# A weight stream issued from two engines instead of one

### What is the reference?

```python
D_MODEL = 2048; SEQ = 512; D_FF = 4 * D_MODEL; CONV_WIDTH = 31      # all float32

mod = silu(c) @ ada_w + ada_b                       # six vectors: shift, scale, gate, twice
h = rms_norm(x, norm1_g) * (1 + scale1) + shift1
u = h @ w_in + b_in; a, gt = split(u, 2); u = a * sigmoid(gt)
u = causal_depthwise_conv(u, w_dw, width=31) + b_dw
x = x + gate1 * (silu(layer_norm(u)) @ w_out + b_out)
h = rms_norm(x, norm2_g) * (1 + scale2) + shift2
x = x + gate2 * (square(relu(h @ w1)) @ w2)
return rms_norm(x, final_g)
```

### What was edited?

The odd units, apart from the last four units of the stream, are no longer issued by SP but by GpSimd, which waits for the same use of unit - 7 ahead of each. The semaphores of landing are 14 instead of 7, so that a semaphore belongs to a slot and an issuing engine. The transfers' bytes, the slots and the order of use stay.

```diff
-        raw_in = [sem(f"raw_in{i}") for i in range(SLOTS)]
+        raw_in = [sem(f"raw_in{i}") for i in range(2 * SLOTS)]
...
         def wait_unit(eng, unit):
-            eng.wait_ge(raw_in[unit % SLOTS], 16 * (unit // SLOTS + 1))
+            eng.wait_ge(raw_in[unit % (2 * SLOTS)], 16 * (unit // (2 * SLOTS) + 1))
...
             for unit in range(NU):
+                if unit % 2 and unit < NU - TAIL_UNITS:
+                    continue
                 if unit >= SLOTS:
                     wait_used(sp, unit - SLOTS)
                 if unit < NU - TAIL_UNITS:
-                    sp.dma_start(slot(unit), stream[unit]).then_inc(raw_in[unit % SLOTS], 16)
+                    sp.dma_start(slot(unit), stream[unit]).then_inc(raw_in[unit % (2 * SLOTS)], 16)
...
             pool.affine_select(out=ident[:], in_=ident[:], compare_op=ALU.not_equal, fill=1.0, base=0,
                                pattern=[[-1, P]], channel_multiplier=1).then_inc(ident_set, 1)
+            for unit in range(1, NU - TAIL_UNITS, 2):
+                if unit >= SLOTS:
+                    wait_used(pool, unit - SLOTS)
+                pool.dma_start(slot(unit), stream[unit]).then_inc(raw_in[unit % (2 * SLOTS)], 16)
```

### Where does the old version spend its time?

One profiled execution on the slowest core, in us unless ns is written; L12 is line 12 of the kernel. 1 busy time (PEld: TensorE's weight loads), 2 busy tenths in 40 slices (PEclk: granted clock), 3 DMA queues, 4 the chain that ended last, 5 costly groups with the idle time before them and its releaser, 6 DMA issues.

```text
span 860.6 us, 5427 instructions; the slowest of 8 cores (852.1 to 860.6 us)
## 1 busy us (share of the span) xinstructions
PE 540.7 (63%) x1800; PEld 304.2 (35%) x1800; DVE 642.6 (75%) x974; ACT 325.6 (38%) x367; POOL 0.7 (0%) x6
## 2 busy tenths in 40 slices
PE   6000059878983444558778888777777777777722
PEld 4000023333431111113456555454444555544511
DVE  0976726899889995445388888786777777777888
ACT  3211100000001400000367776666666575767522
POOL 0000000000000000000000000000000000000000
PEclk9999999999997687679799999999999989999955
DMA  8999999999999999999999999999999999999992
GB/s 265 334 340 341 342 336 339 342 343 339 341 342 342 343 340 342 347 337 349 345 342 345 337 345 343 339 345 342 345 342 341 338 340 341 343 344 340 344 343 100
DMA packets 21197, 287.25 MB, mean 334 GB/s; under 512 B 2353, under 2 KB 2737, under 8 KB 3377
## 3 DMA queue, kind: packets, MB, share of 16 engines
q1 hardware_dynamic: 21170, 286.92, 97.7%
HBM read 286.38 MB, written 0.52 MB: 333 GB/s over the span
## 4 chain that ended last, share of the span: by engine, by line
DMA 59%; DVE 24%; PE 8%; ACT 5%; issue 4%; SPq 1%; DVEq 0%; ACTq 0%
DMA raw<-stream 59%; DVE wlo L681 9%; PE ps L233 8%; DVE raw L572 7%; DVE conv L619 5%; ACT whi L406 4%; SPq L221 0%; ACT relu L515 0%; DVE x L722 0%; DVE h L695 0%; DVE conv L616 0%; DVE u L603 0%; DVE normed L689 0%; DVE centred L646 0%; DVE centred L641 0%
## 5 line engine op out<-in xcount | busy, mean ns | idle before, releaser
L681 DVE TENSOR_TENSOR wlo<-raw,whi 128x2048 fp32r<-128x2048 f32 x128 | 288.1, 2287 | 80.4 <-ACT whi L406 80.0
L406 ACT ACTIVATE whi<-raw 128x2048 fp32r<-128x2048 f32 x128 | 239.4, 1906 | 97.1 <-DMA raw<-stream 93.9
L572 DVE SCALAR_TENSOR_TENSOR raw<-raw,cs 128x2048 f32<-128x2048 f32 (+1 forms) x98 | 216.1, 2243 | 65.2 <-DMA raw<-stream 65.0
L233 PE MATMUL ps<-raw,h 128*94 128x512 f32 x256 | 123.3, 635 | 114.2 <-DMA raw<-stream 114.2
L233 PEld LDWEIGHTS ps<-raw,h 128*94 128x94 f32 x256 | 42.8, 173 | 184.0 <-issue 176.8
L233 PE MATMUL ps<-raw,z 128*64 128x512 f32 x128 | 71.0, 711 | 56.0 <-DMA raw<-stream 49.5
L233 PE MATMUL ps<-wlo,hid 128*128 128x512 f32 x256 | 77.6, 426 | 37.3 <-DVE wlo L681 35.7
L233 PE MATMUL ps<-wlo,h 128*128 128x512 f32 x256 | 78.4, 429 | 26.7 <-DVE wlo L681 24.3
L619 DVE SCALAR_TENSOR_TENSOR conv<-u,pr,conv 128x64 f32<-128x64 f32 x480 | 94.7, 274 | 0.0
L233 PE MATMUL ps<-whi,h 128*128 128x512 f32 x256 | 74.0, 412 | 15.1 <-ACT whi L406 8.8
L233 PE MATMUL ps<-whi,hid 128*128 128x512 f32 x256 | 74.0, 412 | 10.8 <-ACT whi L406 10.3
(11 more groups left out here) (74 smaller groups left out, 241.0 us busy)
## 6 DMA issues: line engine op xcount, KB each, us to landing
raw<-stream SPq DMA_DIRECT2D x132, 2048.0 KB, 36.0
raw<-stream SPq DMA_DIRECT2D x7, 1024.0 KB, 33.3
xh<-x SPq DMA_DIRECT2D x1, 752.0 KB, 6.0
raw<-stream SPq DMA_DIRECT2D x1, 512.0 KB, 33.6
raw<-stream SPq DMA_DIRECT2D x2, 256.0 KB, 27.0
out<-normed SPq DMA_DIRECT2D x2, 192.0 KB, 1.9
pr<-par SPq DMA_DIRECT2D x1, 383.0 KB, 7.5
out<-normed SPq DMA_DIRECT2D x1, 128.0 KB, 1.7
```

The source lines that it names most:

```text
L233: return pe.matmul(to, stationary, moving, start=first, stop=last, skip_group_check=True)
L406: act.activation(whi[:, p % WS, :], slot(unit)[:, lo:lo + PIECE], ACT.Copy).then_inc(whi_done, 1)
L572: dve.scalar_tensor_tensor(source, source, 1.0, cs[:, at:at + n], ALU.mult, ALU.mult, accum_out=mod[:, column:column + 1]).then_inc(ada_us ...
L681: dve.tensor_tensor(wlo[:, p % WS, :], slot(unit)[:, lo:lo + PIECE], whi[:, p % WS, :].bitcast(F32), ALU.subtract).then_inc(wlo_done, 1)
```

### How long did it take before?

| | |
|---|---|
| time, median of 3 runs | 860.28 us (859.82 to 860.66) |
| span of the profiled execution, slowest core | 860.6 us (cores: 852.1 to 860.6) |
| busy: TensorE, VectorE, ScalarE, GpSimd | 63%, 75%, 38%, 0% |
| DMA packets of SP's queue, share of 16 engines | 97.7% |
| moved | 287.25 MB, mean 334 GB/s |
| transfers of 2 MB, issue to landing | 132, median 36.0 us |

### What was expected?

The prediction took the stream of weights, at DMA share 1.00 and 342 GB/s, to bound the kernel. About nothing in the body plus 4 us at the end made 860.3 + 4 = 864 us, range 846 to 880.

### What happened to the run time?

Run time went up by 1.1%.

The changed kernel takes 870.62 us (865.88 to 871.43, four runs) against 860.05 us (859.62 to 860.66): a ratio of 1.011, with an interval of 1.0085 to 1.0136. It is slower by about 10 us. The profiled execution's slowest core took 868.7 us, against 860.6 us before.

The account below looks back on a forecast made before the run.

Parts of the forecast that it names:

- Slower, and 864 us with a range of 846 to 880: Whole kernel: 860.3 us plus 4 us at the end; chances slower 0.50, within 0.2% 0.20, faster 0.30.
- An even unit and the odd one beside it land near each other: Stream of weights: two queues share the engines, so units land in pairs instead of one every 6.1 us.
- In the body the bytes set the pace and this nets to about nothing; six units are outstanding either way: Body of the stream: the changed landing order costs about nothing, as the DMA share is already 1.00.
- The last odd unit, on GpSimd's queue, lands up to 6 us late, and 4 us of it are on the path: End of the stream: sharing engines with SP's units 130 and 132 delays this unit 0 to 6 us; 4 us taken.
- GpSimd's issues are not on the path: Issuing: half of SP's 0.33 us issues move to GpSimd; none lies on the path, so no time is gained.
- The way to the other side: Whole stream: a second queue fills small gaps, 349 GB/s instead of 342, 16 us less, 849 us; chance of faster 0.30.

### Why was the prediction right in its direction and wrong in its steps?

The main cause: with two queues sharing the DMA engines, units land in pairs and their last parts lag, and the convolution stage starts 11.5 us later (TensorE's first matmul on its weights at 127.7 us instead of 116.2). VectorE has no slack there to win that back, and the slots that the transfers wait for near 300 us are VectorE's to free. There the ring's slots are held by units that wait for VectorE or have nearly landed, GpSimd waits 26.5 us for one slot, and the DMA runs dry: from 230 to 330 us the slowest core moved 315 GB/s instead of 342, worth 7.9 us of the 8.1 us between the two profiled executions. Over all eight cores it is 6.3 us of 8.3 us.

The test of it: the same change with VectorE's convolution shortened to 17 of 31 taps started the stage as late, had no dry stretch (DMA share 1.00 from 280 to 330 us) and took 0.9982 of the time of the kernel before (0.9953 to 1.0010), where the full change took 1.0033 (1.0009 to 1.0058) on that chip. That shows what makes the stretch dry. It does not show that every microsecond of the loss is made there: the short convolution was not run with SP alone, and in that run a longer end (3 to 4 us) and a faster stream (about 3 us) nearly cancel. With GpSimd issuing odd units only up to unit 39, and SP the rest in order, the dry stretch came back and the mean span of the eight cores grew by 2.3 us, with the full change on that chip by 1.8 us.

- Slower, and 864 us with a range of 846 to 880: 870.62 us was measured, 10.6 us more than before where 4 us were forecast. The direction and the range held, but not by the terms of the sum; that is luck.
- An even unit and the odd one beside it land near each other: right. VectorE waits once for two units, with the pair's first product after 3.65 us of waiting and the second unit already there.
- "In the body the bytes set the pace and this nets to about nothing; six units are outstanding either way": this step failed, and it is the one that made the time. The bytes set the pace only while slots come free in time. In the convolution stage a block takes VectorE 17.5 us against 18.4 us for its three units, so a delay of 10 us is kept to the end of the stage, and there the number outstanding does fall: the DMA share was 0.54 and 0.53 in two stretches of 5 us. The term was put at 0 and measured 7.9 us on the slowest core, 6.3 us over eight cores.
- The last odd unit, on GpSimd's queue, lands up to 6 us late, and 4 us of it are on the path: this step failed too. GpSimd's last unit was there when VectorE came to it, and the last wait was for the even unit before it, one of SP's. Measured between the slowest cores, the delay was 8.5 us ahead of the end and 8.1 us behind it, so the end added nothing; over the eight cores it added about 1 us. The mechanism is not wrong as such: where the last two whole units landed within 1.0 us of each other, in the change with the short convolution, the end was 3 to 4 us longer than before. In the change they landed 1.0 to 3.9 us apart.
- GpSimd's issues are not on the path: right. With all units issued by GpSimd in order the kernel took 1.0012 of the time before (0.9981 to 1.0043).
- The way to the other side, a rate raised by the second queue: not on the chip of the result, where 343 GB/s stood against 342 from 390 to 800 us. On the second chip of the experiments the rate was 0.5% higher with the change and 0.8% with the short convolution, which gave back part of the loss; no run shows why.

What stays open: why the last parts of a unit lag more with two queues, by 7.3 us behind the middle part of unit 14 instead of 2.6. Together with the 6.7 us by which the middle part is late, about what a pair explains, this makes the 11.4 us of delay at the end of the first stage. It is also open why the dry stretch, worth 3.7 to 4.0 us of streaming on the second chip, lengthens the mean span there by 1.8 to 2.3 us only.

### What carries over to other kernels?

A DMA share of 1.00 says that bytes are the limit now; it does not say how far the next consumer is from running out of slack. Before the order in which a ring's transfers land is changed, look for the stage in which the engine that frees the slots needs nearly as long as the stream (here 17.5 us against 18.4), and ask what a delay of one or two units does there. A second issuing queue had little to add to a stream that one queue kept full (0.1% in rate on one chip, 0.5% on another), and it took away the order of landing on which a consumer that works in order relies.

### What did the runs show of the hardware?

- One queue of 2 MB transfers was as fast from GpSimd as from SP: 1.0012 (0.9981 to 1.0043), at 0.53 us an issue against 0.33 us.
- With one queue the last of a unit's 16 landing events came 2.9 us behind the middle one (unit 14, mean of eight cores), from SP and from GpSimd alike; with the units split between the two it was 5.6 us on one chip and 3.8 us on another.
- Cutting each transfer into two of 8 KB runs took 1.0011 (0.9992 to 1.0031) of the time in one queue on one chip, and 1.0099 (1.0067 to 1.0131) on another when the halves went through two queues, there with the DMA share at 1.00 and 335 GB/s.
- In both kernels in which GpSimd joined midway, a dry stretch followed (DMA shares of 0.81 from 280 to 330 us and 0.61 from 450 to 460 us), as it would if transfers on a fresh queue take bandwidth from those already in flight on the other.
- The kernel before took 860.1 us beside the change's first runs and 875.4 to 876.2 us on the chips of the experiments, with about 342 and 338 GB/s.
